# A mixture-of-experts transformer layer: its recurrent output, mixing, projection and routing done by token halves

## What was changed

The recurrent output is made, normed, mixed, projected, turned, routed and ranked for tokens 0 to 127 first, then for 128 to 255. The first half's output is computed inside the chain (chunk 2), and the pieces stand at other places. The mixing's matmuls have 128 moving columns instead of 256 and are twice as many; a quarter's projection is two steps, all four of the first half before those of the second. The reciprocal root is the exponential of -0.5 times the logarithm, both on ScalarE, in place of a root there and a reciprocal on VectorE. The first expert's gather is split by halves as well. Loads wait for the later counts.

```diff
--- before.py
+++ after.py
@@ -83,8 +83,8 @@
 PIECES = [(1, 4 * n + 2 * h, 2, C_PDIL, 2, 4 * n + 2 * h) for n in range(2) for h in range(2)]
 PIECES += [(2, 4 * n + mt, 1, C_PMEM + n, 4, mt) for n in range(2) for mt in range(4)]
 PIECE_PLACES = {("level", 3, 2): (0,), ("level", 3, 3): (1,), ("level", 3, 4): (2,), ("inner", 3): (3,),
-                ("chain", 0): (4,), ("chain", 1): (5,), ("chain", 2): (6,), ("chain", 3): (7,), ("sums", 0): (8,),
-                ("squares", 0): (9,), ("squares", 1): (10, 11)}
+                ("state", 0): (4,), ("chain", 1): (5,), ("state", 1): (6,), ("state", 2): (7,), ("rest", 0): (8,),
+                ("rest", 1): (9,), ("rest", 2): (10,), ("rest", 3): (11,)}
 MIX = ((0, 0), (0, 4))
 MIX_CHUNKS = ((C_PRWKV, 4), (C_PRWKV + 1, 4))
@@ -370,9 +370,9 @@
             elif n < C_PRWKV:
                 sp.wait_ge(sem("piece_done"), max(m for m in range(len(PIECES)) if PIECES[m][3] == n) + 1)
             elif n < C_OUT:
-                sp.wait_ge(sem("mix_done"), n - C_PRWKV + 1)
+                sp.wait_ge(sem("mix_done"), n - C_PRWKV + 3)
             else:
-                sp.wait_ge(sem("out_done"), n - C_OUT + 1)
+                sp.wait_ge(sem("out_done"), n - C_OUT + 5)
@@ -616,7 +616,9 @@
                 if gb == 1:
                     dst = hT[:, first:first + blocks]
                 else:
-                    dst = (g.kT[:, m - 4] if m < 8 else g.rT[:, m - 8]).unsqueeze(1)
+                    if m >= 8:
+                        dve.wait_ge(sem("piece_mixed"), m - 7)
+                    dst = g.kT[:, m % 4].unsqueeze(1)
                 gates = g.gates[:, 8 * gb + first:8 * gb + first + blocks]
                 tt(dst, bank(m % 2)[:, 0:blocks * SEQ].rearrange("p (k n) -> p k n", k=blocks), gates, ALU.mult) \
                     .then_inc(sem("piece_out"), 1)
@@ -663,6 +665,30 @@
                 nc.vector.tensor_copy(tokens(g.Y0), by_d[:, :, 5 * L:6 * L]) \
                     .then_inc(sem("wz_out"), 1)
+        half = lambda v, i: v[:, :, i * P:(i + 1) * P]
+        Y = g.Y0
+        def y_add(i):
+            dve.wait_ge(sem("y_done"), i + 1)
+            tt(half(Y, i), half(Y, i), bank(4 + i).rearrange("p (k n) -> p k n", k=4), ALU.add) \
+                .then_inc(sem("y_summand"), 1)
+        def y_centre(i):
+            dve.wait_ge(sem("y_summed"), i + 1)
+            own.link(stt(half(g.y_rwkv, i), cut(bank(6 + i), k=4), -1.0 / HD, half(Y, i), ALU.mult, ALU.add))
+            tt(half(Y, i), half(g.y_rwkv, i), half(g.y_rwkv, i), ALU.mult).then_inc(sem("y_squared"), 1)
+        def y_finish(i):
+            y = half(g.y_rwkv, i)
+            dve.wait_ge(sem("gains_set"), 1)
+            dve.wait_ge(sem("y_root"), i + 1)
+            own.link(tt(y, y, half(Y, i), ALU.mult))
+            own.link(tt(y, y, half(g.gT, i), ALU.mult))
+            tt(y, y, half(g.dec, i), ALU.add).then_inc(sem("y_rwkv_set"), 1)
         for c in range(NCH):
             i, cb = c // 2, L * (c % 2)
             if c == 0:
@@ -675,47 +701,40 @@
             piece_out(("chain", c))
             if c == NCH - 1:
                 break
+            if c == 2:
+                y_add(0)
             dve.wait_ge(sem("s_done"), c + 1)
             s1 = g.S_hist[:, c + 1].rearrange("p (k n) -> p k n", k=4)
             own.link(tt(g.S_hist[:, c + 1], bank(3)[:, 0:256], g.S_hist[:, c], ALU.add))
             tt(s1, s1, g.p_last[:, :, c:c + 1].broadcast_to([P, 4, HD]), ALU.mult) \
                 .then_inc(sem("s_set"), 1)
             dve.wait_ge(sem("s_set"), c + 1)
-        Y = g.Y0
+            piece_out(("state", c))
+        y_centre(0)
+        piece_out(("rest", 0))
+        y_finish(0)
+        y_add(1)
+        piece_out(("rest", 1))
+        y_centre(1)
+        piece_out(("rest", 2))
+        y_finish(1)
+        piece_out(("rest", 3))
+        def mix_out(i, q):
+            gb, first = MIX[q]
+            t = half((g.rT, g.kT)[q], i)
+            dve.wait_ge(sem("piece_mixed"), 8)
+            dve.wait_ge(sem("mix_done"), 2 * i + q + 1)
+            dst = half(hT[:, first:first + 4], i)
+            tt(t, cut(bank(2 + 2 * i + q), k=4), half(g.gates[:, first:first + 4], i), ALU.mult) \
+                .then_inc(sem("mix_out"), 1)
+            dve.wait_ge(sem("mix_out"), 2 * i + q + 1)
+            tt(dst, dst, t, ALU.add).then_inc(sem("mixed"), 1)
         for i in range(NT):
...
-        for q in range(2):
-            c = slice(2 * q, 2 * q + 2)
-            dve.wait_ge(sem("y_summed"), q + 1)
-            own.link(stt(g.y_rwkv[:, c], cut(bank(6 + q), k=2), -1.0 / HD, Y[:, c], ALU.mult, ALU.add))
-            tt(g.kT[:, c], g.y_rwkv[:, c], g.y_rwkv[:, c], ALU.mult).then_inc(sem("y_squared"), 1)
-        dve.wait_ge(sem("gains_set"), 1)
-        for q in range(2):
-            c = slice(2 * q, 2 * q + 2)
-            piece_out(("sums" if q == 0 else "squares", 0))
-            dve.wait_ge(sem("y_root"), q + 1)
-            own.link(nc.vector.reciprocal(g.kT[:, c], g.kT[:, c]))
-            own.link(tt(g.y_rwkv[:, c], g.y_rwkv[:, c], g.kT[:, c], ALU.mult))
-            own.link(tt(g.y_rwkv[:, c], g.y_rwkv[:, c], g.gT[:, c], ALU.mult))
-            tt(g.y_rwkv[:, c], g.y_rwkv[:, c], g.dec[:, c], ALU.add).then_inc(sem("y_rwkv_set"), 1)
...
+            for q in range(len(MIX)):
+                mix_out(i, q)
     def mixer_scalar(act):
         own = Own(act, sem("act_steps"))
@@ -852,11 +871,13 @@
                 gates_out(("level", r, lv), ACT.Sigmoid)
             gates_out(("inner", r), ACT.Sigmoid)
+        for i in range(NT):
+            root = g.Y0[:, :, i * P:(i + 1) * P]
+            nc.scalar.activation(g.stat[:, 60:61], g.stat[:, 63:64], ACT.Ln, bias=g.eps_norm)
+            act.wait_ge(sem("var_done"), i + 1)
+            own.link(nc.scalar.activation(root, cut(bank(6 + i), k=4), ACT.Ln, bias=g.eps_gn, scale=1.0 / HD))
+            nc.scalar.activation(root, root, ACT.Exp, scale=-0.5).then_inc(sem("y_root"), 1)
         nc.scalar.activation(g.stat[:, 60:61], g.stat[:, 63:64], ACT.Sqrt)
-        for q in range(2):
-            act.wait_ge(sem("var_done"), q + 1)
-            nc.scalar.activation(g.kT[:, 2 * q:2 * q + 2], cut(bank(6 + q), k=2), ACT.Sqrt, bias=g.eps_gn,
-                                 scale=1.0 / HD).then_inc(sem("y_root"), 1)
     def mixer_tensor(pe):
         mm, tr = nc.tensor.matmul, nc.tensor.transpose
...
@@ -1129,30 +1150,8 @@
...
+        def outputs(i):
...
-        pe.wait_ge(sem("y_summand"), 2)
-        for q in range(2):
-            mm(bank(6 + q), g.head_ones, g.Y0[:, 2 * q:2 * q + 2], start=True, stop=True) \
-                .then_inc(sem("y_summed"), 1)
-        def mix(q):
+        def head_sums(i, squared):
+            pe.wait_ge(sem("y_squared" if squared else "y_summand"), i + 1)
+            mm(bank(6 + i), g.head_ones, g.Y0[:, :, i * P:(i + 1) * P], start=True, stop=True) \
+                .then_inc(sem("var_done" if squared else "y_summed"), 1)
+        def mix(i, q):
             load_wait(C_PRWKV + q)
             w = cut(g.ring(C_PRWKV + q), k=4)
             for mt in range(4):
-                o = bank(2 + 2 * q, 2)[:, mt * SEQ:(mt + 1) * SEQ]
+                o = bank(2 + 2 * i + q)[:, mt * P:(mt + 1) * P]
                 for k in range(4):
-                    ins = mm(o, w[:, k, mt * P:(mt + 1) * P], g.y_rwkv[:, k], start=(k == 0), stop=(k == 3))
+                    ins = mm(o, w[:, k, mt * P:(mt + 1) * P], g.y_rwkv[:, k, i * P:(i + 1) * P], start=(k == 0),
+                             stop=(k == 3))
             ins.then_inc(sem("mix_done"), 1)
-        piece(("sums", 0))
-        for q in range(2):
-            pe.wait_ge(sem("y_squared"), q + 1)
-            mm(bank(6 + q), g.head_ones, g.kT[:, 2 * q:2 * q + 2], start=True, stop=True) \
-                .then_inc(sem("var_done"), 1)
-            piece(("squares", q))
+        for c in range(NCH):
+            i, cb = c // 2, L * (c % 2)
+            cr, ct = slice(cb, cb + L), slice(c * L, (c + 1) * L)
...
+            piece(("chain", c))
+            if c == 2:
+                outputs(0)
+            if c == NCH - 1:
+                break
+            pe.wait_ge(sem("u_set"), c + 1)
...
+            piece(("state", c))
+        head_sums(0, False)
+        piece(("rest", 0))
+        head_sums(0, True)
+        pe.wait_ge(sem("u_set"), NCH)
+        outputs(1)
+        piece(("rest", 1))
+        head_sums(1, False)
+        piece(("rest", 2))
+        pe.wait_ge(sem("y_rwkv_set"), 1)
+        mix(0, 0)
+        head_sums(1, True)
+        mix(0, 1)
+        piece(("rest", 3))
         pe.wait_ge(sem("y_rwkv_set"), 2)
-        for q in range(len(MIX)):
-            mix(q)
+        mix(1, 0)
+        mix(1, 1)
         pe.wait_ge(sem("piece_mixed"), 8)
-        pe.wait_ge(sem("mixed"), 2)
-        def project_out(pe, q):
-            n = C_OUT + q
-            load_wait(n)
-            w = cut(g.ring(n), k=KD)
-            if q >= 2:
```

(219 more changed lines are left out.)

83 lines of the change are left out of this document (30 added, 53 removed).

## The computation

```python
y = rwkv7_scan(r, decay, k, v, -kk, kk * a)            # 8 heads of 64
mu = jnp.mean(y, axis=-1, keepdims=True)
var = jnp.mean(jnp.square(y - mu), axis=-1, keepdims=True)
yn = (y - mu) * lax.rsqrt(var + GN_EPS) * ln_w + ln_b
y_rwkv = (yn + bonus) * g
mixed = (gate[0] * (y_rwkv @ p_rwkv) + gate[1] * (y_dil @ p_dil) + gate[2] * (y_mem @ p_mem))
x = x + mixed @ w_out
h = rms_norm(x, ln2)
top_vals, top_idx = lax.top_k(h @ w_router + b_router, 4)
# each expert e: its tokens' rows of h, in blocks of up to 64
hb = xb @ w1[e] + b1[e]                                # 1024 -> 2048
out = act(hb[:, ::2], hb[:, 1::2]) @ w2[e] + b2[e]     # 1024 -> 1024
```

## Where the time went without the edit

| | before |
|---|---|
| median of 3 runs | 1432.29 us |
| the profiled execution: its time, its span | 1431.18 us, 1429.3 us |
| TensorE matmul (PE) busy | 1316.5 us (92%) |
| TensorE weight load (PEld) busy | 712.1 us (50%) |
| VectorE (DVE) busy | 359.3 us (25%) |
| ScalarE (ACT) busy | 302.3 us (21%) |
| GpSimd (POOL) busy | 29.4 us (2%) |
| moved by DMA | 453.27 MB, mean 317 GB/s |

### Its profile

The page is one execution under the profiler, slowest core; times in us unless marked ns, Lnnn a source line. Parts: engine busy times, 40 slices in busy tenths (PEclk is TensorE's granted clock), DMA queues, the critical chain, the costliest instruction groups (busy, mean ns, idle before and its releaser), DMA issues.

```text
span 1429.3 us, 21346 instructions
## 1 busy us (share of the span) xinstructions
PE 1316.5 (92%) x8985; PEld 712.1 (50%) x8985; DVE 359.3 (25%) x832; ACT 302.3 (21%) x494; POOL 29.4 (2%) x62
## 2 busy tenths in 40 slices
PE   7999999999988899999999999999999989998997
PEld 6887877788767733333333333333333333333332
DVE  3336854423343411121112111111111111111211
ACT  2131122421100211221122112211321131112221
POOL 4001000000000000000000000000000000000000
PEclk9999999999978999999999999999999999999999
DMA  8534331112109379999999999999999999999996
GB/s 285 191 118 148 118 118 59 60 61 91 61 30 384 135 301 426 429 427 426 428 428 428 428 428 428 428 429 428 428 428 429 428 428 428 429 428 428 428 428 257
DMA packets 71502, 453.27 MB, mean 317 GB/s; under 512 B 4168, under 2 KB 43164, under 8 KB 46876
## 3 DMA queue, kind: packets, MB, share of 16 engines
q1 hardware_dynamic: 70700, 450.91, 77.0%
q0 software_dynamic: 704, 1.61, 0.3%
q10 hardware_dynamic: 48, 0.01, 0.0%
HBM read 451.46 MB, written 1.05 MB: 317 GB/s over the span
## 4 chain that ended last, share of the span: by engine, by line
PE 80%; DMA 10%; issue 4%; DVE 3%; ACT 2%; POOL 0%; ACTq 0%; DVEq 0%; SPq 0%; POOLq 0%
PE banks L1651 25%; PE banks L1664 14%; PE banks L914 8%; PE banks L973 6%; DMA arena<-w 5%; DMA shared_arena<-w 5%; PE banks L1639 4%; PE banks L1620 3%; PE banks L1674 3%; PE banks L912 2%; PE banks L1208 2%; PE banks L1095 2%; PE banks L1060 1%; ACT arena L1547 1%; PE banks L1185 1%
## 5 line engine op out<-in xcount | busy, mean ns | idle before, releaser
L1651 PE MATMUL banks<-shared_arena 128*64 128x512 f32 x1280 | 294.3, 608 | 3.2 <-DMA shared_arena<-w 2.5
L1472 DVE TENSOR_TENSOR arena<-banks,shared_arena 128x512 f32<-128x512 f32 x64 | 44.0, 687 | 740.8 <-PE banks L1674 740.8
L1651 PEld LDWEIGHTS banks<-shared_arena 128*64 128x64 f32 x1280 | 90.1, 137 | 196.2 <-issue 187.7
L1651 PE MATMUL banks<-arena,shared_arena 128*64 128x512 f32 x768 | 171.6, 595 | 3.1 <-DMA arena<-w 3.1
L1664 PE MATMUL banks<-shared_arena 128*64 128x512 f32 x640 | 146.2, 597 | 16.7 <-DVE arena L1446 11.1
L1547 ACT ACT_TABLE_LOAD x32 | 41.1, 1283 | 482.8 <-PE banks L1651 482.8
L1651 PEld LDWEIGHTS banks<-arena,shared_arena 128*64 128x64 f32 x768 | 53.3, 137 | 117.0 <-issue 109.2
L914 PE MATMUL banks<-arena 128*128 128x256 f32 x480 | 106.6, 384 | 1.2 <-DMA arena<-w_in 1.2
L914 PEld LDWEIGHTS banks<-arena 128*128 128x128 f32 x480 | 92.5, 193 | 16.2 <-issue 2.0
L973 PE MATMUL banks<-arena 128*128 128x256 f32 x384 | 92.5, 386 | 0.8 <-ACT shared_arena L812 0.8
L1664 PE MATMUL banks<-arena,shared_arena 128*64 128x512 f32 x384 | 87.7, 598 | 5.2 <-DVE arena L1446 5.2
(11 more groups left out here) (322 smaller groups left out, 1143.5 us busy)
## 6 DMA issues: line engine op xcount, KB each, us to landing
shared_arena<-w SPq DMA_DIRECT2D x120, 2048.0 KB, 25.0
arena<-w SPq DMA_DIRECT2D x72, 2048.0 KB, 25.4
arena<-w_in SPq DMA_DIRECT2D x30, 1024.0 KB, 5.2
arena<-w_mem_kv SPq DMA_DIRECT2D x4, 1024.0 KB, 5.0
arena<-w_out SPq DMA_DIRECT2D x4, 1024.0 KB, 5.1
arena<-p_mem SPq DMA_DIRECT2D x2, 1024.0 KB, 5.2
arena<-p_rwkv SPq DMA_DIRECT2D x2, 1024.0 KB, 4.9
arena<-x SPq DMA_DIRECT2D x2, 512.0 KB, 4.2
```

Of the source, the lines that this page charges most:

```text
L1472: tt(cut(g.hb.rearrange("p a n -> p (a n)"), k=8), cut(bank(TURN_BANK[h]), k=8), bias.unsqueeze(2).broadcast_to([P, 8, CAP]), ALU.add).the ...
L1651: ins = mm(bank(H_BANK[h])[CAP * gr:CAP * gr + CAP, :], g.x_cols[:, k, :], w[:, k % 2, h, gr], start=(k == 0), stop=(k == KD - 1))
```

## Measured

The edit saved 1.6% of the run time.

The changed kernel takes 1408.26 us (median of 4 runs, 1407.51 to 1411.67) beside 1432.45 us before (4 runs, 1431.11 to 1433.42, one more than in the table above): a ratio of 0.9836 with a 95% interval of 0.9819 to 0.9854, or 24.2 us by the medians. The span of its profiled execution is 1406.3 us, 23.0 us shorter than before; 1408.11 us was that execution's time.

A forecast was written before the change was run, and what follows sets the result against it. The prediction took the gapless expert weight stream as the bound, so the first expert's start sets the end. About 16 us before the projection, nothing in it and some 2 us after sum to 18 us: 1415 us, range 1409 to 1423.

The forecast's parts named there:

- The bound: From the first expert on, weights stream at 428 GB/s without a gap, so the end moves as that expert's start.
- The sum before the projection: From the last chain piece to the output projection, 51.8 us: 35.5 us of TensorE work remain, about 16 us go.
- pieces 7.7 us: TensorE work after 398.57 us: about four pieces of 1.93 us each, 7.7 us.
- outputs 7 us: TensorE work after 398.57 us: the second half's outputs and the first half's cost inside the chain, some 7 us.
- the mixing 16.8 us: TensorE work after 398.57 us: the mixing, counted at 16.8 us.
- half of it is idle time, a part is the clock: Before the projection, of the 16 us: half idle time, part clock, which denser work should hold (pieces 3.45 against 1.93 us).
- the shorter tail: After the projection only the second half is turned, routed, ranked and gathered: some 2 us less.
- the projection neither gain nor loss: At the output projection: the same matmuls, 256 columns wide, in another order, nothing gained.
- The risks named: Mixing to first expert: late weight loads and low clock through doubled instructions eat all 18 us, 1436 us; slower 0.03.
- Twice the matmuls at half the columns: In the mixing: a cost set against the gain, without its own size; low clock might stay through the doubled instructions.
- The last output weights: Before the projection: load only after the last piece, behind half of the mixing, yet should land in time.
- the expert loads: Before the first expert: queue behind output weights, still in time; filling eight slots takes about 40 us, 50 are left.

## Looking back

### Why the gain was larger than predicted

**The main cause.** The kernel before had TensorE waiting for VectorE and ScalarE between the recurrence and the projection, and the waits cost twice: by themselves, and by the clock that fell among them. Working by token halves put useful matmuls into the waits. From the piece ahead of the recurrence's last products to the projection's first matmul the traces have 73.8 us before and 56.7 us after, 17.1 of the 23.0 us by which the span fell. With only this part of the change, and projection and router as before, the kernel took 1411.96 us beside 1426.24 (ratio 0.9848 to 0.9924).

**How much of it is the clock.** Useless matmuls in the same waits, with nothing else moved, brought the kernel before from 1426.24 to 1419.69 us (ratio 0.9933 to 0.9964) and this stretch from 73.8 to 65.6 us. A second trace of the changed kernel kept the full clock in this stretch and took 51.9 us; it differs from the filled one by 13.7 us, which is the reordering and the shorter root together (about 2 us of it is what the useless matmuls cost and the clock that they didn't save). So this trace of the kernel before lost 8.2 us to the clock, and the changed kernel's first trace lost 4.8 us: 13.7 + 8.2 - 4.8 = 17.1 us. Most of the stretch's gain is order and root, and 3.4 us, or some 5 with those 2, is clock. The 8.2 us belong to an execution of 1431.18 us; the kernel before also has executions of 1421.54 us, with a mean granted clock of 0.990 instead of 0.983. The clock's loss is no fixed place in the changed kernel either: soon after the same wait of 1.49 us one piece took 3.59 us in its first trace and 1.93 in its second, and the second then took 3.8 us more in the first expert. In the Trainium skill, "TensorE: Matmul & The Clock Gate", section "What's actually happening", the activity monitor runs free of the program, so that the number of slow matmuls varies from run to run. These two traces agree with it.

**The bound held to about 2 us.** The prediction said that the experts stream weights at 428 GB/s to the end, so that the end moves by what the first expert's start moves. The start moved by 21.2 us and the span by 23.0 us; in the second trace of the changed kernel the start moved by 25.8 us and the span by 23.7. What holds is the stream behind the first expert: from three loads that wait for its matmuls to the end every trace has 896.6 to 897.6 us. The first expert itself is not fixed, since its matmuls run at either clock.

**The sum before the projection was right in total, partly by luck.** It counted 35.5 us of TensorE work left after the chain's last piece and a gain of 16 us. Measured from the same place on the clock (398.57 us), the projection began 34.9 us later, with a gain of 16.9 us. But the terms differ: pieces 7.7 us where 10.8 were left, 2.2 us of chain products counted at nothing, outputs 7 us where 3.8 were left (the first half's stood earlier), the mixing 16.8 us where it took 14.3. Its reading "half of it is idle time, a part is the clock" stood on the clock being held, and in the first trace it was not: in the chain pieces took 3.59 and 3.66 us instead of 1.93.

**The step that failed is the price of everything behind the projection's start.** The prediction gave the shorter tail 2 us, called the projection neither gain nor loss, and gave the first expert nothing. From the projection's first matmul to the first expert's the traces have 44.3 us before and 40.1 us after, 4.3 us less (4.2 in the second trace). Three kernels with the undivided tail at full clock (the shorter root alone, the mixer's halves alone, the waits filled) take 42.8 us there, so 2.75 us is the work by halves (ranking and gathering one half only behind the last projection) and 1.5 us is the clock: the first two quarters took 15.57 us before and take 14.05 us when no low clock is brought along. The first expert gives 1.3 us more in the first trace, again by its clock, and the end 0.6 us, of which no cause is shown. That makes 17.1 + 4.3 + 1.3 + 0.6 = 23.3 us by stages where the prediction had 18, and the median of 1408.26 us lies just under the range's lower end of 1409 us. In the second trace the same excess is spread otherwise: 21.9 us in the stretch before the projection and 2.5 us lost in the first expert. Common to both is the 4.2 to 4.3 us in the term priced at 2, and 18.4 and 19.4 us in the stretch and the first expert together where the prediction had 16. So the shorter tail was priced at 2 us where it measured 2.7, the projection at nothing where it gained 1.5, and the clock was counted only up to the projection's start, with no room in the range for what it gives or takes elsewhere.

**The shorter root is worth about 3 us by itself, and perhaps more through the clock.** A logarithm and an exponential in place of a root and VectorE's reciprocal, alone in the kernel before, gave 1423.69 beside 1426.24 us, which the interval (0.9963 to 1.0006) doesn't tell from nothing; in the trace the way from the variance to the mixing was 3.1 us shorter. Taken back from the changed kernel it cost 7.0 us by the medians, of which the trace shows 2.8 us behind the first variance sum and about 3 us of low clock ahead of it. The mean granted clock was 0.989 to 0.990 in all four executions so changed and 0.993 to 0.995 with the shorter root; that the reciprocals themselves bring the low clock is likely by this, and not shown. The Trainium skill, "ScalarE: Activation LUTs", section "Table sets: the hidden batching unit", counts one table load for a logarithm followed by an exponential, since one set has both. This trace doesn't agree: a load of 1.28 us stands between the two and another ahead of the next logarithm, so the measurement decides. Each root costs 2.6 us on ScalarE (0.69 + 1.28 + 0.63) against 0.69 us there and 3.3 us on VectorE before.

**The risks named.** Twice the matmuls at half the columns cost 0.2 us: the mixing took 14.3 us in the changed kernel and 14.08 us undivided at full clock. The last output weights were asked for at 426.33 us, behind half of the mixing, and yet not later than in the kernel before (428.67 us), and the expert loads behind them; TensorE never waited for them, and the DMA queue was busy from 430 to 470 us at a share of 1.00 to 1.05.

**The router's halves alone gave nothing.** With the mixer as before and only projection, router and gather by halves, the time was 1431.22 beside 1426.24 us (ratio 0.9997 to 1.0043). Its tail was 2.7 us shorter at equal clock, and the first expert 2.5 us longer at the low one. In three of the four traces with the tail by halves the first expert took 39.8 to 39.9 us to its loads, against 35.6 to 37.4 us in the four with the undivided tail. What the halved tail adds to the mixer's halves is not cleanly shown either: from the projection's first matmul to those loads it is 78.4 us with the mixer's halves alone, and 76.2 and 80.0 us in the two traces with both. One part is clear: with the projection undivided TensorE waits 1.6 us for the second half's gated sums, and by halves that wait is gone.

### What to carry to other kernels

Where TensorE waits often for short vector steps ahead of a long stream, count its idle time and then, from pieces of equal work, what its clock loses around it; here order and root were worth 13.7 us of the stretch and the clock cost 8.2. To size it, put useless matmuls into the waits: that shows in one run what a gapless order gets from the clock alone. And carry the clock's state through every stage behind the edit: the same two projection quarters took 15.57 us when they began at the low clock and 14.05 us when they didn't.

### What the runs showed that was not expected

- The clock fell in the kernel before at about 391 us, after 10 us (380 to 390) in which TensorE was busy 7.53 us and no single wait was longer than 1 us. In the changed kernel it fell once at 382.5 us and once, behind the same wait, not at all.
- Two traced executions of one program had spans within 0.7 us of each other, with stages that differ by 4.8 and 3.8 us in opposite directions. A stage's length from one trace is no more certain than that.
- The kernel before has medians of 1432.45, 1426.24 and 1430.18 us in three sets of runs, the last two on different chips, and spreads over 10.7 us on one chip; the changed kernel stays within 1404.77 to 1411.67 us over 8 runs in two sets.
- 64 fp32 matmuls with 128 columns take 7.14 us, and 64 with 256 columns 14.05 us: weight loads of 128 x 128 stay hidden even behind the shorter ones, though they fill 9.29 of 10 us there.
